# A transformer block on eight cores: stores staged in two places, three weight loads issued later, one statistic and several scalings moved

## The chip, the cores and the metric

The kernel is one program on the 8 cores of one Trainium2 chip. Every core runs the same instructions on its own share of the data, and no data passes between cores. A time is the device time of the slowest core in microseconds (us). Below, PE is TensorE (matrix products), DVE is VectorE, ACT is ScalarE, POOL is GpSimd, SP is SyncE (here it only issues DMA transfers), PSUM is the memory of eight banks that PE writes, and SBUF the working memory.

## The reference, cut to what matters

One layer of a diffusion backbone, on 16 prompts of 256 tokens and 8 latent grids of 2048 tokens, model width 1024, feed-forward width 2816:

```
x = x + 0.5*gt1 * swiglu(rmsnorm(x)*(1+sc1)+sh1, f1_gate, f1_up, f1_down)   # swiglu = (silu(h@gate) * (h@up)) @ down
h = rmsnorm(x)*(1+scm)+shm
qa, ka, va, qb, kb, vb, gates = split(h @ w_in)
y_na  = neighbourhood attention (8 heads, 8x16 window, bias table) + all 256 cached context keys, one softmax
y_swa = window attention (8 query heads, 2 key heads, rotary, sink) + all context keys
merged = sigmoid(g_na)*(y_na @ w_branch_na) + sigmoid(g_swa)*(y_swa @ w_branch_swa)
x = x + gtm * (merged @ w_out)
x = x + 0.5*gt2 * swiglu(rmsnorm(x)*(1+sc2)+sh2, f2_gate, f2_up, f2_down)
y = rmsnorm(x) * norm_final
```

The shifts, scales and gates (sh, sc, gt) come from silu(c) @ w_ada + b_ada. Context tokens attend to their own prompt alone, and their keys and values are outputs as well.

## The kernel before, in words

Each core takes one latent grid (2048 tokens) and two prompts (512 tokens): 2560 tokens in five tiles of 512, numbered 0 to 4, of which tile 4 holds the context. Activations lie feature-major: `xT` holds the residual in float32 as eight chunks of 128 features for each tile, `hT` the normalised input in bfloat16.

A Python list `plan` is written once, and each engine walks through it and emits its own part of every entry. So the order of the plan is the order of the instructions on every engine, and semaphores alone join the engines. The entries that matter here:

- `("sq", n, t, cs)`: ACT squares chunks `cs` of tile t for norm n into `sqb` (line 822). Norm 0 is before the first feed-forward, 1 before the mixers, 2 before the second feed-forward, 3 the final one.
- `("st", n, t)`: the mean over features. For most tiles PE multiplies the eight squared chunks by a matrix of ones, eight matmuls (line 590). For the tiles in the list `ADDED` (line 28), POOL adds the chunks first (line 1150, seven additions) and PE needs one matmul (line 586). ACT then makes the inverse root (lines 831, 833) in `rstd`.
- `("nm", n, t, cs)`: the scaling. DVE writes xT * scale * rstd into the ring `tmpn` of four (line 956; for the final norm line 950, in place), ACT adds the shift and writes `hT` (line 839).
- `gate`, `up`, `dn`: a feed-forward step (g, t) has 256 of the 2816 hidden features for one tile. PE makes gate and up products for two chunks (line 604, four groups of eight matmuls, the quarters q = 0 to 3 of the step), ACT the silu (line 849), DVE the product (line 968). The down product of the step before follows in pieces of 2 matmuls (line 620), two pieces in each quarter, in a ring of three PSUM banks; DVE adds each piece to xT (line 979, called an update here), which also frees its bank.
- `pj`: the projections of the mixers (line 557). "vn" are values of the first attention, "qn" and "kn" its queries and keys, "qs", "ks", "vs" those of the second attention.
- `S`, `PV`, `div`: scores (line 709), exponent (lines 875, 878; DVE adds a bias table first, line 1041), products with the values and the sums (line 751), and POOL's division (line 1161). Scores run three steps ahead of their products. Between the steps of unit c stand the projections for unit c + 1.

The context's values must leave as an output: for tokens 2048 to 2559 ACT copies each of the four vn results to a staging buffer `vst` (line 797) and SP stores it (line 1212). The four buffers lie where `qn` and `kn` number 1 are written next, so DVE waits for the stores (line 998) before the first projection for head pair 1 (line 1005).

POOL's queue issues the weights: `mixer_loads` sends, once the last scaling for norm 1 is done, bias table 0, the second attention's cached keys and values, bias table 1, the second attention's three weights (`w_qs`, `w_ks`, `w_vs`), and the query and key weights for head pair 2. Bias table 2 follows behind the last division of head pair 0.

## Time and profile before

| | |
|---|---|
| time, median of 3 runs | 1928.7 us (1926.91 to 1929.9) |
| the profiled execution | 1928.22 us, its longest span 1926.7 us (core 5) |
| spans of the eight cores | 1917.5 to 1926.7 us |
| busy on core 5: PE, DVE, ACT, POOL | 93%, 63%, 33%, 13% |
| chain that ended last | PE 81%, DVE 5%, issue 5%, DMA 4%, ACT 4%, POOL 1% |

A span runs from a core's first to its last instruction; the device time adds 1.5 us around it. A busy share is a mean over stages that have different limits, and PE's matmuls are pipelined, so that the busy time of one matmul (380 ns) is longer than the step from one to the next. Where an engine waits, a row names what ended the wait. The stages of core 5 are the first feed-forward to about 668 us, the projections of the first attention to 730, first attention to 885, second attention to 1050, gates and output projection to 1300 with a last part at 1321 and 1356, and the second feed-forward to the end.

### The profile page before, as it was taken

Reading aid. Unit: us, or ns where it says so; the run is one execution under the profiler, and the core shown is the slowest. Engines: PE = TensorE matmul, PEld = TensorE weight load, DVE = VectorE, ACT = ScalarE, POOL = GpSimd, SP = SyncE. Lnnn points to the kernel's source line nnn. Section 1 sums busy time; section 2 is a strip of 40 time slices with the busy share of each in tenths; the row PEclk is TensorE's granted clock in tenths of the full one; section 3 lists DMA queues with packets and bytes.
Section 4 is the critical chain, followed back from the end, with each engine's and each line's share of the span. In section 5 each row is a group of like instructions: output and inputs, shape, how many; then the busy total and the mean of one; then the engine's idle time right before and its main releaser. Section 6 shows DMA issues by size and latency. Waiting matters only on the chain.

```text
span 1926.7 us, 30956 instructions; the slowest of 8 cores (1917.5 to 1926.7 us)
## 1 busy us (share of the span) xinstructions
PE 1801.0 (93%) x10116; PEld 816.7 (42%) x10116; DVE 1207.9 (63%) x1710; ACT 642.4 (33%) x943; POOL 253.2 (13%) x256
## 2 busy tenths in 40 slices
PE   2899999999999898998887999999999999999996
PEld 1344444444444343444333444444444444444442
DVE  1387666666667835666775443456776666666689
ACT  2562111111114645774777222235521111111144
POOL 1000000000003200115442000033200000000033
PEclk9899999999999999999998999999999999999998
DMA  9943324333112554242211411071021111111114
GB/s 185 226 93 55 70 41 74 59 55 55 34 34 88 137 113 84 54 87 59 75 56 42 95 19 32 17 197 44 1 55 34 21 25 34 34 34 34 34 45 175
DMA packets 21784, 130.28 MB, mean 68 GB/s; under 512 B 2560, under 2 KB 3968, under 8 KB 12672
## 3 DMA queue, kind: packets, MB, share of 16 engines
q0 software_dynamic: 12672, 74.63, 22.6%
q1 hardware_dynamic: 8960, 53.68, 7.8%
q8 instruction: 89, 1.46, 0.3%
q14 instruction: 63, 0.52, 0.1%
HBM read 178.67 MB, written 23.59 MB: 105 GB/s over the span
## 4 chain that ended last, share of the span: by engine, by line
PE 81%; DVE 5%; issue 5%; DMA 4%; ACT 4%; POOL 1%; another core or an unknown queue 0%; DVEq 0%; ACTq 0%; POOLq 0%; SPq 0%
PE ps L604 37%; PE ps L557 20%; PE ps L620 18%; DMA wslot<-f1w 3%; PE ps L751 2%; PE ps L709 2%; DVE tmpn L1041 1%; ACT sqb L878 1%; DVE xT L979 1%; DMA nv_na<-vst 1%; DVE tmpn L956 1%; PE ps L590 1%; DVE xT L950 1%; PE ps L574 0%; ACT L831 0%
## 5 line engine op out<-in xcount | busy, mean ns | idle before, releaser
L604 PE MATMUL ps<-hT,wslot 128*128 128x512 bf16 x3520 | 840.0, 382 | 15.2 <-DMA wslot<-f1w 7.9
L979 DVE SCALAR_TENSOR_TENSOR xT<-ps,scal,xT 128x512 f32<-128x512 f32 x880 | 619.0, 744 | 196.6 <-PE ps L620 196.0
L604 PEld LDWEIGHTS ps<-hT,wslot 128*128 128x128 bf16 x3520 | 346.0, 98 | 440.0 <-issue 30.8
L620 PE MATMUL ps<-actb,wslot 128*128 128x512 bf16 x1760 | 456.1, 380 | 10.8 <-DVE actb L968 4.2
L849 ACT ACTIVATE sgb<-ps 128x512 f32<-128x512 f32 x220 | 130.9, 595 | 798.7 <-PE ps L604 798.5
L620 PEld LDWEIGHTS ps<-actb,wslot 128*128 128x128 bf16 x1760 | 168.9, 98 | 224.0 <-issue 28.5
L968 DVE TENSOR_TENSOR actb<-ps,sgb 128x512 bf16<-128x512 f32 x220 | 151.8, 690 | 160.4 <-PE ps L604 156.7
L557 PE MATMUL ps<-hT,w_g 128*128 128x512 bf16 x640 | 145.4, 380 | 0.0
L1062 DVE TENSOR_TENSOR tmpn<-ps,tmpn 128x512 f32<-128x512 f32 x80 | 55.3, 692 | 121.6 <-PE ps L557 121.6
L875 ACT ACTIVATE sqb<-tmpn 128x1024 bf16<-128x1024 f32 (+4 forms) x104 | 96.7, 948 | 76.5 <-DVE tmpn L1041 58.8
L839 ACT ACTIVATE hT<-tmpn,scal 128x512 bf16<-128x512 f32 x120 | 83.7, 718 | 90.3 <-DVE tmpn L956 89.9
L956 DVE SCALAR_TENSOR_TENSOR tmpn<-xT,scal,rstd 128x512 f32<-128x512 f32 x120 | 96.2, 823 | 8.7 <-ACT rstd L833 8.5
L822 ACT ACTIVATE sqb<-xT 128x512 bf16<-128x512 f32 x160 | 89.8, 619 | 31.7 <-DMA xT<-x_fm 14.1
L900 ACT ACTIVATE tmpn<-ps 128x512 f32<-128x512 f32 x80 | 47.7, 597 | 155.6 <-PE ps L557 155.6
L557 PEld LDWEIGHTS ps<-hT,w_g 128*128 128x128 bf16 x640 | 62.7, 98 | 76.2 <-issue 1.4
L1161 POOL TENSOR_TENSOR yT<-osb,rstd 128x512 bf16<-128x512 f32 x40 | 52.1, 1302 | 237.0 <-ACT rstd L891 237.0
L751 PE MATMUL ps<-sqb,one 128*64 128x512 bf16 (+12 forms) x688 | 82.9, 280 | 0.0
L878 ACT ACTIVATE sqb<-ps 128x1024 bf16<-128x1024 f32 x80 | 79.3, 1010 | 2.7 <-PE ps L709 2.7
L1150 POOL TENSOR_TENSOR ssum<-ssum,sqb 128x512 f32<-128x512 f32 x60 | 74.9, 1248 | 30.4 <-ACT sqb L822 24.3
L557 PE MATMUL ps<-yT,w_g 128*128 128x512 bf16 x320 | 75.6, 379 | 0.3 <-POOL yT L1161 0.3
L557 PE MATMUL ps<-hT,w_qk 128*128 128x512 bf16 x320 | 73.4, 383 | 2.6 <-ACT sqb L878 2.0
L1092 POOL DMA_DIRECT2D wslot<-f2w x22 | 11.7, 532 | 463.5 <-PE ps L604 327.2
(102 smaller groups left out, 1206.0 us busy)
## 6 DMA issues: line engine op xcount, KB each, us to landing
adas<-w_ada POOLq DMA_DIRECT2D x17, 1024.0 KB, 11.4
wslot<-f1w POOLq DMA_DIRECT2D x11, 1024.0 KB, 9.4
wslot<-f2w POOLq DMA_DIRECT2D x11, 1024.0 KB, 8.1
xT<-x_fm SPq DMA_DIRECT2D x5, 2048.0 KB, 17.5
scrX<-xT SPq DMA_DIRECT2D x5, 2048.0 KB, 7.2
xT<-scrX SPq DMA_DIRECT2D x5, 2048.0 KB, 13.3
csT<-c_cs SPq DMA_DIRECT2D x16, 512.0 KB, 3.8
y_fm<-xT SPq DMA_DIRECT2D x8, 1024.0 KB, 3.9
```

What stands on the lines that cost most here:

```text
L557: mm = e.matmul(out, lhs, rhs, start=(i == 0), stop=(i == n - 1))
L604: mm = e.matmul(banks[u.b], wv[:, c, j * 128:(j + 1) * 128], hT[:, c, tsl(t)], start=(c == 0), stop=(c == 7))
L620: mm = e.matmul(banks[u.b], wdv[:, j, dc * 128:(dc + 1) * 128], actb[k % 3][:, j, :], start=(j == 0), stop=(j == G - 1))
L751: mm = e.matmul(out, values(s, hh, blk) if b == 4 else one64[:], p_tile(s)[:, hh, off:off + n], start=s.first and i == 0, stop=s.final and ...
L822: e.activation(sqb[:, c, :], xT[:, HOME[t], c, :], AF.Square).then_inc(sq_full, 1)
L839: e.activation(hT[:, c, tsl(t)], tmpn[:, i % 4, :], AF.Identity, bias=scal[:, ph, 1, c, kind(t):kind(t) + 1], scale=1.0).then_inc(h_done, 1)
L849: e.activation(sgb[i % 2][:], banks[ug.b], AF.Silu).then_inc(ps_free[ug.b], 1)
L875: e.activation(p_tile(s), l_tile(s), AF.Exp).then_inc(p_full, 1)
L878: e.activation(p_tile(s), s_banks(s), AF.Exp, scale=0.125).then_inc(p_full, 1)
L956: e.scalar_tensor_tensor(tmpn[:, i % 4, :], xT[:, HOME[t], c, :], scal[:, ph, 0, c, kind(t):kind(t) + 1], rstd[:, n % 3, :], ALU.mult, ALU ...
L968: e.tensor_tensor(actb[k % 3][:, j, :], banks[bu.b], sgb[i % 2][:], ALU.mult).then_inc(ps_free[bu.b], 1)
L979: e.scalar_tensor_tensor(xT[:, HOME[t], dc, :], banks[u.b], scal[:, ph, 2, dc, kind(t):kind(t) + 1], xT[:, HOME[t], dc, :], ALU.mult, ALU. ...
```

## The change

Five edits, in the order of the diff. Tile 0 of norm 2 leaves `ADDED`: its mean is made by eight matmuls, without POOL. In the feed-forward steps that scale four chunks for a coming tile (an `nm` entry of three numbers), the scaling of a quarter stands ahead of its two updates and no longer behind them. The mean of tile 4 for norm 1 is taken behind two more value blocks, and its scaling starts one tile later, at the first two value blocks of tile 2. The staging buffers 2 and 3 lie elsewhere (in the space of `yT` for the second attention), and DVE waits for two of the stores ahead of head pair 1 and for the other two ahead of head pair 2; ACT's first copy waits for the spill of all five tiles. The three weights of the second attention are issued behind the weights for head pair 3.

```
-ADDED = [(1, 0), (1, 1), (1, 2)] + [(2, t) for t in range(5)] + [(3, t) for t in range(4)]
+ADDED = [(1, 0), (1, 1), (1, 2)] + [(2, t) for t in range(1, 5)] + [(3, t) for t in range(4)]
...
-            if sq and dc in (0, 2):
-                squares(*sq, range(2 * dc, 2 * dc + 4))
+            at0 = 0 if sq in ADDED else 2
+            if sq and dc in (at0, at0 + 2):
+                squares(*sq, range(2 * (dc - at0), 2 * (dc - at0) + 4))
...
+                if nm and len(nm) == 3:
+                    scale(*nm[:2], range(nm[2] + q, nm[2] + q + 1))
                 n = len(todo) // 4
                 for i, (g1, t1, dc) in enumerate(todo[n * q:n * q + n]):
                     down(ph, g1, t1, dc)
...
-                elif nm and len(nm) == 3:
-                    scale(*nm[:2], range(nm[2] + q, nm[2] + q + 1))
...
             squares(1, 4)
-            norm(1, 4)
         for b in range(4):
             proj("vn", 0, 4 * t + b)
-            if t == 0 and b == 1:
-                norm(1, 3)
-            if t < 2 and b >= 2:
-                scale(1, 3 + t, range(4 * b - 8, 4 * b - 4))
+            if t < 2 and b == 1:
+                norm(1, 3 + t)
+            if t == 0 and b >= 2:
+                scale(1, 3, range(4 * b - 8, 4 * b - 4))
+            if t == 2 and b < 2:
+                scale(1, 4, range(4 * b, 4 * b + 4))
...
-        vst = [put(f"vst{i}", [128, 512], F32, R0 + 56320 + 2048 * i) for i in range(4)]
+        vst = [put(f"vst{i}", [128, 512], F32, R0 + (56320, 58368, 20480, 22528)[i]) for i in range(4)]
...
-                        e.wait_ge(d_spill[4], 16)
+                        for d in d_spill:
+                            e.wait_ge(d, 16)
...
-                        if i == 1 and t == 0:
-                            for d in d_st:
+                        if i in (1, 2) and t == 0:
+                            for d in d_st[2 * i - 2:2 * i]:
                                 e.wait_ge(d, 16)
...
                 bias_load(1)
-                e.dma_start(out=w_qs[:]..., in_=wq_sw).then_inc(d_wsk, 16)
-                e.dma_start(out=w_ks[:]..., in_=wk_sw).then_inc(d_wqn, 16)
-                e.dma_start(out=w_vs[:]..., in_=wv_sw).then_inc(d_wvs, 16)
                 qk_load(2)
...
                         if s.c == 0:
                             qk_load(3)
+                            e.dma_start(out=w_qs[:]..., in_=wq_sw).then_inc(d_wsk, 16)
+                            e.dma_start(out=w_ks[:]..., in_=wk_sw).then_inc(d_wqn, 16)
+                            e.dma_start(out=w_vs[:]..., in_=wv_sw).then_inc(d_wvs, 16)
                         if s.c < 2:
                             bias_load(s.c + 2)
```

The changed kernel's lines stand two or three further down: 559 for 557, 592 for 590, 971 for 968, 982 for 979, 959 for 956, 1101 for 1098.

PE at the start of the mixers, from the second two value blocks of tile 0 on (`w_vn` are the weights of vn, `w_qk` those of qn and kn, `ones_b` the matrix of ones of a mean). Before:

```order
L557 MATMUL ps<-w_vn,hT 128x512 x16
L557 MATMUL ps<-hT,w_qk_68 128x512 x16
L590 MATMUL ps<-sqb,ones_b 128x512 x8
L557 MATMUL ps<-w_vn,hT 128x512 x32
L557 MATMUL ps<-hT,w_qk_68 128x512 x16
```

And now:

```order
L559 MATMUL ps<-w_vn,hT 128x512 x16
L559 MATMUL ps<-hT,w_qk_68 128x512 x16
L559 MATMUL ps<-w_vn,hT 128x512 x16
L592 MATMUL ps<-sqb,ones_b 128x512 x8
L559 MATMUL ps<-w_vn,hT 128x512 x16
L559 MATMUL ps<-hT,w_qk_68 128x512 x16
```

The eight matmuls of tile 4's mean stand behind 16 more matmuls of the values.

DVE in the second feed-forward, the end of the last step ahead of tile 4's first one (`actb` is the product of silu and up, `sgb` the silu, `tmpn` a scaling, `xT` an update). Before:

```order
L968 TENSOR_TENSOR actb_60<-ps,sgb_62 128x512
L979 SCALAR_TENSOR_TENSOR xT<-ps,scal,xT 128x512 x2
L956 SCALAR_TENSOR_TENSOR tmpn<-xT,scal,rstd 128x512
L979 SCALAR_TENSOR_TENSOR xT<-ps,scal,xT 128x512 x2
L968 TENSOR_TENSOR actb_58<-ps,sgb_61 128x512
```

And now:

```order
L971 TENSOR_TENSOR actb_60<-ps,sgb_62 128x512
L959 SCALAR_TENSOR_TENSOR tmpn<-xT,scal,rstd 128x512
L982 SCALAR_TENSOR_TENSOR xT<-ps,scal,xT 128x512 x4
L971 TENSOR_TENSOR actb_58<-ps,sgb_61 128x512
L982 SCALAR_TENSOR_TENSOR xT<-ps,scal,xT 128x512 x4
```

The last scaling stands ahead of two updates that it followed; the same holds for all four quarters of 16 such steps, eight in each feed-forward.

POOL's queue, from the loads behind norm 1 to bias table 2 (`bias_77` and `bias_78` are the two buffers of the bias tables, `w_qk_69` and `w_qk_70` buffers of the query and key weights). Before:

```order
L1098 DMA bias_78<-bias 128x6760
L1127 DMA w_qs<-wq_sw 128x4096
L1128 DMA w_ks<-wk_sw 128x1024
L1129 DMA w_vs<-wv_sw 128x1024
L1095 DMA w_qk_70<-wqk_na 128x2048
L1161 TENSOR_TENSOR yT<-osb,rstd 128x8x4x16 x4
L1161 TENSOR_TENSOR yT<-osb,rstd 128x512
L1095 DMA w_qk_69<-wqk_na 128x2048
L1098 DMA bias_77<-bias 128x6760
```

And now:

```order
L1101 DMA bias_78<-bias 128x6760
L1098 DMA w_qk_70<-wqk_na 128x2048
L1161 TENSOR_TENSOR yT<-osb,rstd 128x8x4x16 x4
L1161 TENSOR_TENSOR yT<-osb,rstd 128x512
L1098 DMA w_qk_69<-wqk_na 128x2048
L1165 DMA w_qs<-wq_sw 128x4096
L1166 DMA w_ks<-wk_sw 128x1024
L1167 DMA w_vs<-wv_sw 128x1024
L1101 DMA bias_77<-bias 128x6760
```

The loads of `w_qs`, `w_ks` and `w_vs` have moved from behind bias table 1 to ahead of bias table 2. In the output projection PE's single matmul of line 586 for tile 0 has become eight of line 592 at the same place, and POOL's seven additions for it are gone.

## Rows read from the trace of the kernel before

**Rows 1.** The page: busy time, share of the span, instructions.

```profile
PE 1801.0 (93%) x10116; PEld 816.7 (42%) x10116; DVE 1207.9 (63%) x1710; ACT 642.4 (33%) x943; POOL 253.2 (13%) x256
```

**Rows 2.** Spans and clocks of two of the cores.

```profile
core 2: 1922.5 us, clock 0.977
...
core 5: 1926.7 us, clock 0.983
```

**Rows 3.** What PE waited for: total us, times, longest us.

```profile
PE ps L709 <- DVE kn L1005: 6.1, 1, 6.1
```

**Rows 4.** Timeline, core 5: start us, us, engine, line, operation, count [idle before, releaser].

```profile
722.85 5.40 SPq L1212 DMA_DIRECT2D nv_na<-vst  x4
...
742.98 0.69 DVE L1005 CAST qn<-ps 128x512 bf16<-128x512 f32 x1 [9.69 <-DMA nv_na<-vst]
...
744.41 0.55 PE L709 MATMUL ps<-qn,kn 64*128 64x192 bf16 x4 [6.06 <-DVE kn L1005]
...
747.61 4.64 PE L557 MATMUL ps<-hT,w_qk 128*128 128x512 bf16 x16
```

**Rows 5.** Stretches of core 5: busy us by engine, PEclk, DMA share, GB/s.

```profile
715.00:720.00 5.00, 5.00 (x25) 2.33 (x24) 0.51 (x2) 1.17 (x2) 0.00 (x0) 1.00 0.99 141
745.00:750.00 5.00, 5.00 (x33) 1.82 (x34) 3.28 (x4) 4.57 (x7) 0.00 (x0) 0.53 0.01 3
790.00:800.00 10.00, 9.77 (x107) 4.71 (x106) 7.05 (x8) 7.76 (x11) 1.34 (x1) 1.00 1.05 170
```

**Rows 6.** Issue to landing of the vst stores, us.

```profile
DMA to landing us min/median/max: 12.7/13.2/15.0
```

**Rows 7.** DMA issues of 785 to 815 us: KB, us to landing.

```profile
bias<-bias POOLq DMA_DIRECT2D x1, 1690.0 KB, 17.3
```

**Rows 8.** Timeline: two issues of bias tables, and a first use.

```profile
700.44 0.53 POOL L1098 DMA_DIRECT2D bias<-bias  x1 [31.26 <-DVE tmpn L956]
...
786.28 0.55 POOL L1098 DMA_DIRECT2D bias<-bias  x1
...
814.37 1.06 DVE L1041 SCALAR_TENSOR_TENSOR tmpn<-ps,bias 128x880 f32<-128x880 f32 x1
```

**Rows 9.** Timeline around tile 4's mean.

```profile
676.62 3.62 PE L557 MATMUL ps<-hT,w_qk 128*128 128x512 bf16 x16
...
683.38 4.27 ACT L822 ACTIVATE sqb<-xT 128x512 bf16<-128x512 f32 x8
684.16 4.22 PE L590 MATMUL ps<-sqb,ones_b 128*128 128x512 bf16 x8 [3.93 <-ACT sqb L822]
688.18 7.12 PE L557 MATMUL ps<-w_vn,hT 128*128 128x512 bf16 x32
```

**Rows 10.** Timeline at the means of tiles 0 and 1 for norm 2.

```profile
1284.56 0.38 PE L586 MATMUL ps<-sqb,ones_b 128*128 128x512 bf16 x1
...
1299.82 1.46 POOL L1150 TENSOR_TENSOR sqb<-ssum,sqb 128x512 bf16<-128x512 f32 x1
...
1301.42 0.38 PE L586 MATMUL ps<-sqb,ones_b 128*128 128x512 bf16 x1 [2.67 <-POOL sqb L1150]
```

**Rows 11.** Timeline where tiles 3 and 4 begin in a feed-forward.

```profile
136.74 0.63 ACT L833 ACTIVATE rstd<-rstd 128x512 f32<-128x512 f32 x1
...
138.19 0.38 PE L604 MATMUL ps<-hT,wslot 128*128 128x512 bf16 x1 [1.19 <-ACT hT L839]
...
1414.77 0.38 PE L604 MATMUL ps<-hT,wslot 128*128 128x512 bf16 x1 [1.43 <-ACT hT L839]
```

**Rows 12.** Timeline in the last steps of the first feed-forward.

```profile
627.30 1.28 ACT L831 ACT_TABLE_LOAD   x1
...
632.60 0.69 DVE L968 TENSOR_TENSOR actb<-ps,sgb 128x512 bf16<-128x512 f32 x1 [1.59 <-ACT sgb L849]
```

**Rows 13.** The page's costliest groups: busy us, mean ns | idle before.

```profile
L956 DVE SCALAR_TENSOR_TENSOR tmpn<-xT,scal,rstd 128x512 f32<-128x512 f32 x120 | 96.2, 823 | 8.7 <-ACT rstd L833 8.5
```

**Rows 14.** Core 2, the same wait as in rows 4.

```profile
739.68 0.37 PE L709 MATMUL ps<-qn,kn 64*128 64x192 bf16 x4 [1.23 <-DVE kn L1005]
```

More of the change, by code:

```diff
@@ L1126, in mixer_loads @@
                 bias_load(1)
-                e.dma_start(out=w_qs[:].rearrange("p k n -> p (k n)"), in_=wq_sw).then_inc(d_wsk, 16)
-                e.dma_start(out=w_ks[:].rearrange("p k n -> p (k n)"), in_=wk_sw).then_inc(d_wqn, 16)
-                e.dma_start(out=w_vs[:].rearrange("p k n -> p (k n)"), in_=wv_sw).then_inc(d_wvs, 16)
                 qk_load(2)
@@ L1164, in pool @@
                             qk_load(3)
+                            e.dma_start(out=w_qs[:].rearrange("p k n -> p (k n)"), in_=wq_sw).then_inc(d_wsk, 16)
+                            e.dma_start(out=w_ks[:].rearrange("p k n -> p (k n)"), in_=wk_sw).then_inc(d_wqn, 16)
+                            e.dma_start(out=w_vs[:].rearrange("p k n -> p (k n)"), in_=wv_sw).then_inc(d_wvs, 16)
                         if s.c < 2:
```

## The prediction, made before the changed kernel ran

> **What bounds the kernel now.** I read the page's first part first: PE is busy 93% of the span, the next engine 63% [rows 1]. So PE's own work is nearly all of the time, and only its idle gaps, the stretches at its lower clock and matmuls added or taken away can move the end. Then I read the cores: the slowest, core 5, has 1926.7 us, and core 2 has 1922.5 [rows 2]. The kernel's time is the slowest core's, so a gap that only some cores have is worth less than its length. Then I read PE's waits and the timeline around each place that the diff touches. The reader is to see four gaps.
>
> First, at the start of the first attention, DVE sits idle for 9.69 us until the stores of `vst` have landed, and PE idles 6.06 us for the kn copy that stands behind it [rows 3, 4]. After that PE runs at a granted clock of 0.53 from 745 to 750, which is mostly the lower level of 1.2 GHz [rows 5], and the 16 projections at 747.61 take 4.64 us [rows 4], where 16 take 3.62 at full clock [rows 9]. Second, PE waits 3.93 us for ACT's squares at tile 4's mean [rows 9]. Third, it waits 2.67 us for POOL's sum of tile 1 in the output projection [rows 10]. Fourth, it waits 1.19 to 1.43 us for the last scaled chunk where tiles 3 and 4 begin in a feed-forward [rows 11].
>
> **The change part by part, on core 5.** All terms are set against the profiled execution: 1928.22 us, 1.5 more than its span of 1926.7. The median of the runs is 1928.7, half a microsecond above it, and I add that at the end.
>
> One full-clock matmul of 512 columns takes (7.12 - 3.62) / 16 = 0.219 us, from 32 against 16 in a row [rows 9].
>
> *Tile 4's mean behind 16 more value matmuls.* ACT starts its eight squares at 683.38 and ends them at 687.65 in either order, as the instructions ahead of them on ACT are the same. PE reaches the mean 16 x 0.219 = 3.5 us later, which fits into the 3.93 us of idle time, and the mean still ends with the last square. Those 16 matmuls are then done where PE idled: -3.5. Bounds: -3.93 (the whole gap), and -2.9 if the one value copy that ACT now makes ahead of the root (about 0.6 us) delays something behind it. What comes late: the scaling of tile 4 on DVE. It ended at 699.7 and released POOL's loads at 700.44 [rows 8]. Now it waits for the first value block of tile 2, and I place its end at 703.1, so the loads start 3.4 us later in time and 6.9 us later against PE's work. Tile 4's `hT` is needed at 715.8, so PE doesn't feel that. Bias table 0 follows its issue by 14.1 to 17.3 us and is needed at about 728, which leaves some 7 us.
>
> *Tile 0 of norm 2 by PE.* One matmul becomes eight, with no gap ahead of it at 1284.56 [rows 10]: +7 x 0.219 = +1.5. POOL's seven additions vanish, but nobody waited for them. Could it shorten the 2.67 us wait? That wait is for tile 1's sum, whose chain (root, scaling of tile 0, squares, seven additions, ended 1301.28) starts at the end of tile 0's mean, as PE's 64 output matmuls do. Both shift together, so the wait stays. Bounds: +1.5, and -1.2 if the wait went as well.
>
> *Scalings ahead of updates.* No instruction is added, and the order changes on DVE alone. At two places (160.51 and 1414.77) PE's 1.43 us are spent on the last scaling, which stood behind two updates of together 1.4 us. It now starts 1.4 us earlier: 2 x -1.35. At 138.19 it gives nothing. There the root ended at 136.74 + 0.63 = 137.37, and the chunk followed it within 0.8 us [rows 11], so ACT's chain ends last: -0.1. In the last steps of the first feed-forward DVE works with hardly a pause. Its one larger pause is 1.59 us for a silu [rows 12], because ACT began its table load at 627.30 only, behind the addition of a shift that waited for a scaling. That scaling now comes 1.3 us earlier, so most of the pause goes, and what DVE gains PE gains later, where it waits for DVE: -1.4 (bounds 0 and -2.5). In the last steps of the second feed-forward DVE fills a 0.3 us pause: -0.2. Sum of this edit: -2.7 - 0.1 - 1.4 - 0.2 = -4.4. Its cost, if the cover is gone: the two updates of a quarter now free their PSUM banks 0.66 us later. By my count from the pitch of a step PE needs the first of them back some 0.9 us after it was free. That is the cover.
>
> *Staging in two places.* DVE now waits for two stores, not four. The four are issued from 722.85 to 728.25, 1.7 us apart [rows 4], and land 12.7 to 15.0 us after issue, 13.2 in the middle [rows 6]. So the second lands at 724.5 + 13.2 = 737.7 in the old frame, where the fourth landed at 742.9. DVE would be ready for the qn copy at 734.5. With two copies of 0.69 us kn is ready at 739.1, where PE stopped at 744.41 - 6.06 = 738.35. So 0.7 us of the gap stays and 5.3 go. Of the lower clock behind the gap I count 1.0 us for the 16 projections (4.64 against 3.62) and 0.5 for the attention matmuls ahead of them, as the clock falls only behind a long gap in this row: 1.5. Together -6.8. Bounds: -3.5 if the second store takes 15.0 us like the slowest and the clock falls all the same; -8.4 if the gap goes whole (6.06) with the most that the stretch of 5 us at 0.53 can have cost (2.35).
>
> *Three weight loads later.* They are 1024, 256 and 256 KB, 1.57 MB, or 9 to 11 us of transfer at 170 or 141 GB/s [rows 5]. They were in the queue while the stores ran. But as the whole batch now starts 6.9 us later against PE's work, the backlog at the first store falls only from about 2.6 to 2.1 MB, so I leave the stores' 13.2 us. At their new place they stand ahead of bias table 2. That was issued at 786.28, landed 17.3 us later at 803.6 [rows 7], and is needed at 814.37 [rows 8]. With 1.57 MB more at 170 GB/s it lands at 812.8, 1.5 us in time. At 141 GB/s it is 0.4 us late. I take 0 (bounds 0 and +3).
>
> Sum on core 5: -3.5 + 1.5 - 4.4 - 6.8 = -13.2, a span of 1913.5. Core 2 has the same gaps but the first, which is 1.23 us there [rows 14]: -3.5 + 1.5 - 4.4 - 1.2 = -7.6, a span of 1914.9. So core 2 or one like it becomes the slowest, and the time is 1914.9 + 1.5 + 0.5 = **1916.9 us**.
>
> **The rivals.**
>
> *A: the stores still hold DVE.* For it: the stores share the transfer engines with the bias tables, which now run later. Against: two stores fewer are waited for. If the second takes 15.0 us or more and the clock falls, core 5 gains 3.5 where I count 6.8: 1926.7 - 9.9 = 1916.8, plus 2.0 = 1918.8, and with a landing 2 us later still, 1920.5. I give it 1920.
>
> *B: the scalings hold up the banks.* The mean of line 956 is 823 ns over 120 [rows 13], and undisturbed ones take 0.74, so POOL's additions beside them cost 120 x 0.083 = 10 us of DVE's time. This now lies ahead of the updates that free the banks, where it lay behind them. The cover of 0.9 us is gone where a scaling takes 1.6. If half of it reaches PE in the late steps, where additions run, that is about +4, and the -1.6 there are lost: 1916.9 + 5.6 = 1922.5. Against: DVE is the bound there anyway, and who waits for whom matters less than DVE's total. The Trainium skill, page "SBUF — State Buffer", section "SBUF: two separate sides", says that a GpSimd operation and a DVE operation with two SBUF inputs take one shared port pair by turns, and that the other fully blocks. By that rule the scaling is the operation that is hit, and an update, with one input in PSUM, isn't, which speaks for B; the trace agrees in that line 956 has 823 ns in the mean against 740 undisturbed [rows 13].
>
> *C: bias table 2 comes late.* At the head of the second unit DVE waits for it, PE behind DVE. To end slower than before by 0.2%, it must eat the 11.8 us gained and 3.9 more. With 1.5 us in hand it would have to land at 831.6, that is 3.98 MB (three loads, table, and 0.5 MB of query and key weights) in 45 us, at 88 GB/s or less. For it: the 2.3 MB of before took 17.9 us with their start-up, 125 GB/s. Against: 170 GB/s was measured in that very stretch, and cores differ by little. It would give 1932.6 and above.
>
> *D: only the gaps in plain sight go.* The gain in the last steps of the first feed-forward is 0, the tail gives nothing, and another gap opens by about 1 us: 1916.9 + 1.6 + 1 = 1919.5.
>
> **How the numbers follow.** Forecast 0.58, A 0.15, B 0.14, D 0.09, C 0.04. The time is the forecast's, 1916.9. The range: down to 1912.5 (core 2 gains part of the clock that it loses as well, and each term lies at its far bound), up to 1922.5, where B ends. That leaves out C, the worst of A and B, and a little below. About 0.2% (3.9 us) is what a measurement of this kernel can tell from no change: faster means below 1924.8, slower above 1932.6. Forecast, A, D and most of B are faster: 0.92. Same takes the rest of B and a mild C: 0.05. Slower is C at full price: 0.03.
>
> **What would show each step.** Tile 4's mean: 16 projections of line 559 where the gap of 3.93 was, and POOL's loads near 704 in time. Norm 2: eight matmuls of line 592 at about 1275, and still a wait of 2.7 us for POOL behind them. Scalings: no wait over 0.3 us where tile 4 begins, one of about 1.2 left where tile 3 begins, and less of the 1.59 us pause on DVE. Staging: DVE waits about 3 us for `vst`, PE less than 1, with no low clock from 735 to 745. Loads: bias table 2 lands 26 to 28 us after its place, DVE without a wait on it. I am wrong if PE has new waits for DVE's updates (B), if DVE waits for the bias table (C), or if the slowest core is one that lost nothing at the first gap and stands above 1916.

## The result, and the profile after

The changed kernel takes 1919.26 us in the median, the kernel before beside it on the same chip 1929.08 us. The ratio is 0.9946, with a 95% interval of 0.9926 to 0.9965. So 0.54% is gained, about 10 us, and 1919.3 stands where 1916.9 was predicted with a range of 1912.5 to 1922.5. On another chip the changed kernel had 1917.0 us (ratio 0.9922, 0.9896 to 0.9948). Executions in which a whole group of cores was slowed are left out everywhere, and as those of the kernel before that stay lie in two groups some 10 us apart, small effects are read against the median of its lower group.

The cores of the profiled execution (1919.95 us), all eight:

```profile
core 0: 1918.4 us, clock 0.984
core 1: 1911.7 us, clock 0.985
core 2: 1914.0 us, clock 0.980
core 3: 1910.3 us, clock 0.981
core 4: 1912.3 us, clock 0.987
core 5: 1909.7 us, clock 0.987
core 6: 1913.4 us, clock 0.979
core 7: 1909.1 us, clock 0.986
```

Core 5, the slowest before, is now among the fastest, and core 0 is last. In the two other executions on this chip cores 4 and 7 were last. So the question is not what core 5 or core 2 gained, but what all cores lost in time and which kind of core is last.

The page of the changed kernel, busy time by engine, answers to [rows 1]:

```profile
PE 1801.0 (94%) x10123; PEld 817.5 (43%) x10123; DVE 1207.0 (63%) x1710; ACT 642.7 (34%) x943; POOL 244.4 (13%) x249
```

PE's share went from 93% to 94%: gaps went, work hardly changed. The timeline of core 0 at the places of [rows 4, 9, 10] (start, duration, what ran, and in brackets the idle time before it and who ended it):

```profile
681.90 4.01 PE L592 MATMUL ps<-sqb,ones_b 128*128 128x512 bf16 x8 [0.48 <-ACT sqb L825]
732.62 0.69 DVE L1008 CAST qn<-ps 128x512 bf16<-128x512 f32 x1 [5.23 <-DMA nv_na<-vst]
734.05 0.37 PE L711 MATMUL ps<-qn,kn 64*128 64x192 bf16 x4 [1.60 <-DVE kn L1008]
1274.79 1.89 PE L592 MATMUL ps<-sqb,ones_b 128*128 128x512 bf16 x8
1293.16 0.59 PE L588 MATMUL ps<-sqb,ones_b 128*128 128x512 bf16 x1 [2.67 <-POOL sqb L1150]
```

Tile 4's mean waits 0.48 us where it waited 3.93. DVE still waits 5.23 us for the stores, and PE 1.60 us for kn. Tile 0 of norm 2 has its eight matmuls at 1274.79, and the wait of 2.67 us for POOL is still there.

To see where the time came from I cut the program at PE's matmuls for the means, which every kernel here has. Each number is the median over the cores on which all these matmuls are in the trace (six of eight), taken from the starts of their rows. The names of the stretches are the times of the marks on core 5 before.

| stretch (us), and what it holds | before | after, the execution above | after, on the other chip |
|---|---|---|---|
| 132 to 604, where tiles 3 and 4 begin | 470.3 (lowest 470.0) | 468.6 (468.6) | 469.9 (468.6) |
| 604 to 672, last steps of the first feed-forward | 67.3 | 65.4 | 65.4 |
| 672 to 1284, projections and attentions | 609.6 | 600.5 | 601.7 |
| 1284 to 1301, tile 0's mean to tile 1's, norm 2 | 16.9 | 18.4 | 18.4 |
| 1301 to 1320, tile 1's mean to tile 2's | 17.8 or 19.0 | 19.3 | 19.3 |
| 1320 to 1390 | 69.5 | 69.9 | 69.9 |
| 1390 to 1847, where tile 4 begins | 457.8 | 456.3 | 456.4 |
| 1847 to 1889, last steps but one | 41.9 | 43.0 | 43.0 |
| 1889 to the end | 38.1 | 37.3 | 36.5 |

Five stretches got shorter, four got longer by together 3.3 to 4.5 us, and the prediction had only 1.5 of these.

The first row needs its lowest value beside the median, for PE waits there for a weight of the first feed-forward on some cores and not on others. Core 0 of the changed kernel:

```profile
192.52 1.02 PE L622 MATMUL ps<-actb,wslot 128*128 128x512 bf16 x4 [1.79 <-DMA wslot<-f1w]
```

Cores 0, 2, 4 and 6 have 1.4 to 1.8 us of this wait and the other four have none. In the kernel before cores 0, 3, 5 and 6 have 1.4 to 1.7. These are the cores that later wait for kn, or wait longest.

### The profile page after: what moved, and what is told of

The parts are those of the page before. It is cut to its first block, busy times and chain, and to the rows that moved or that the text cites. A ratio compares the mean times of both kernels' runs of the same rounds, so it can differ in the third digit from the quotient of the medians.

```text
span 1918.4 us, 30960 instructions; the slowest of 8 cores (1909.1 to 1918.4 us)
## 1 busy us (share of the span) xinstructions
PE 1801.0 (94%) x10123; PEld 817.5 (43%) x10123; DVE 1207.0 (63%) x1710; ACT 642.7 (34%) x943; POOL 244.4 (13%) x249
## 4 chain that ended last, share of the span: by engine, by line
PE 82%; DVE 5%; issue 4%; DMA 4%; ACT 3%; POOL 1%; another core or an unknown queue 0%; DVEq 0%; ACTq 0%; POOLq 0%; SPq 0%
PE ps L606 38%; PE ps L559 20%; PE ps L622 19%; DMA wslot<-f1w 3%; PE ps L753 2%; DVE tmpn L1044 2%; PE ps L711 2%; ACT sqb L881 1%; DVE xT L982 1%; DMA nv_na<-vst 1%; DVE xT L953 1%; PE ps L592 1%; PE ps L576 1%; POOL ssum L1150 0%; DVE osb L1053 0%
## 5 line engine op out<-in xcount | busy, mean ns | idle before, releaser
L1150 POOL TENSOR_TENSOR ssum<-ssum,sqb 128x512 f32<-128x512 f32 x55 | 68.6, 1247 | 25.6 <-ACT sqb L825 19.0
```

## The experiments

Each kernel ran beside the kernel before on the same chip: three chips, four kernels on each (chip 2 is the "other chip" of the table above). Times are medians. The lower group of the kernel before has 21 of 24 executions on chip 1, 8 of 11 on chip 2 and 4 of 15 on chip 3, with medians of 1932.2, 1929.3 and 1929.0 us. The measured ratio, with its interval, is to both groups together, and beside it stands the ratio to the lower group's median. Where kernels on different chips are set against each other, only the latter and the stretches are good for it.

| chip, kernel | us | to the lower group | measured ratio |
|---|---|---|---|
| 1, staging alone | 1925.0 | 0.9962 | 0.9963 (0.9949 to 0.9976) |
| 1, scalings alone | 1929.1 | 0.9984 | 0.9975 (0.9960 to 0.9991) |
| 1, tile 4's mean alone | 1933.9 | 1.0008 | 1.0006 (0.9997 to 1.0016) |
| 1, changed kernel, loads back | 1927.8 | 0.9977 | 0.9968 (0.9950 to 0.9986) |
| 2, changed kernel | 1917.0 | 0.9936 | 0.9922 (0.9896 to 0.9948) |
| 2, same, tile 0 to POOL | 1915.4 | 0.9928 | 0.9913 (0.9887 to 0.9939) |
| 2, same, only the last chunk ahead | 1920.2 | 0.9953 | 0.9938 (0.9911 to 0.9965) |
| 2, same, buffers out of the way | 1916.3 | 0.9933 | 0.9914 (0.9879 to 0.9948) |
| 3, loads alone, its own lower group | 1922.0 | 0.9964 | 0.9981 (0.9944 to 1.0018), both groups |
| 3, buffers out of the way, loads back | 1916.4 | 0.9935 | 0.9878 (0.9843 to 0.9913) |
| 3, three parts mended | 1912.2 | 0.9913 | 0.9856 (0.9825 to 0.9888) |
| 3, same, tile 1's sum by PE | 1909.8 | 0.9901 | 0.9841 (0.9806 to 0.9877) |

### The staging alone

```
-vst at R0 + 56320 + 2048 * i                +vst at R0 + (56320, 58368, 20480, 22528)[i]
-if i == 1 and t == 0: for d in d_st:        +if i in (1, 2) and t == 0: for d in d_st[2*i-2:2*i]:
-e.wait_ge(d_spill[4], 16)                   +for d in d_spill: e.wait_ge(d, 16)   # ahead of ACT's first copy
```

> The kernel before, with the staging split over two places and nothing else. My theory (the sum of the prediction): DVE waits for the second store instead of the fourth, so on cores where PE's gap was 5 to 6 us it goes down to 0 to 2, and with the lower clock behind it such a core gains 5 to 7 us; cores whose gap was 1.2 us gain that at most. The slowest core is then one of the latter kind: 1923 to 1925 us, 4 to 5.5 below the kernel before. Rival (the stores hold DVE all the same, because transfers land one behind the other): the second store lands 13 us and more after its issue, PE keeps 3 us or more of wait for the first kn copy, and the time is 1926 or above. A finding of its own would be if the landing time itself (10 us on some cores, 13 on others in the kernel before) changed.

Measured: ratio 0.9963, 7 us less. PE's wait for kn is 1.07 and 1.35 us on cores 0 and 7 and gone on the others. The stretch from 672 to 1284 has 605.6 us, 4.0 less. The stores' landing stayed at 10 to 14 us. The time went further down than I expected, and the theory holds.

### The scalings alone

```
+if nm and len(nm) == 3: scale(...)     # ahead of the updates of the quarter
 for i, (g1, t1, dc) in enumerate(todo[n * q:n * q + n]): down(...)
-elif nm and len(nm) == 3: scale(...)
```

> The kernel before, with the scalings of four-chunk steps ahead of the updates and nothing else. Theory of the prediction: -2.7 us where tiles 4 begin in the two feed-forwards, -0.1 where tile 3 begins, -1.4 in the last steps of the first feed-forward, -0.2 in the tail: -4.4 in all, 1924.5 us. Theory after the trace of the changed kernel: the two waits of 1.43 us at tile 4 are gone (-2.7), the last steps of the first feed-forward gain 0.5 net, and from the steps with POOL's additions in the second feed-forward comes back about +1 to +2, as an update now stands behind a scaling and PE waits for its bank: 1926.5 to 1928. Told apart by the stretches between the means with one matmul: the first theory has none of them longer than before; the second has 0.3 to 0.6 us more in each of the last three steps of tiles 2 to 4 of the second feed-forward.

Measured: ratio 0.9975, 3 to 5 us less. Both theories had a part. By stretches, against the kernel before: 132 to 604 has 468.6 us at its lowest (-1.4; the medians are 470.3 in both kernels, by the wait for the weight), 604 to 672 has 65.4 (-1.9), 1390 to 1847 has 456.6 (-1.1), and 1889 to the end 36.6 (-1.5, some of it clock). And it costs: 1320 to 1390 has +0.4, 1847 to 1889 has +1.15. The sum is -4.3. Where the cost comes from is seen in the tail of the changed kernel, DVE and PE on core 5:

```profile
1832.75 0.75 DVE L953 SCALAR_TENSOR_TENSOR xT<-xT,prm,rstd 128x512 f32<-128x512 f32 x1 [0.83 <-ACT rstd L836]
1833.42 1.40 DVE L982 SCALAR_TENSOR_TENSOR xT<-ps,scal,xT 128x512 f32<-128x512 f32 x2
1838.30 0.59 PE L622 MATMUL ps<-actb,wslot 128*128 128x512 bf16 x2 [0.20 <-DVE xT L982]
```

The first scaling of a tile waits 0.83 us for the root of a mean that was only just taken, and two updates queue behind it. Behind the updates it found the root ready. The same stretch before, DVE on core 5:

```profile
1848.62 1.41 DVE L979 SCALAR_TENSOR_TENSOR xT<-ps,scal,xT 128x512 f32<-128x512 f32 x2
1851.21 1.41 DVE L979 SCALAR_TENSOR_TENSOR xT<-ps,scal,xT 128x512 f32<-128x512 f32 x2 [1.18 <-PE ps L620]
1852.54 0.74 DVE L950 SCALAR_TENSOR_TENSOR xT<-xT,prm,rstd 128x512 f32<-128x512 f32 x1
```

DVE's idle time of 1.18 us there was free, since it waited for PE. Now it waits for ACT, later it lacks the time, and PE waits for a bank. Set matmul beside matmul against the kernel before, PE falls back, each time at a down product, by 0.37 us at 1838.30 and 0.22 at 1848.88, by 0.37 again at 1859.82 and by 0.22 at 1870.39: that is the whole 1.15. (A delay shows as less idle time than it is, since a matmul's busy time is longer than its step.) The 0.4 behind tile 2's mean is of the same kind: 0.11 and 0.28 at two down products on core 1.

### Tile 4's mean alone

```
-            norm(1, 4)                        # behind 0 value blocks of tile 1
+            if t < 2 and b == 1: norm(1, 3 + t)
+            if t == 2 and b < 2: scale(1, 4, range(4 * b, 4 * b + 4))
```

> The kernel before, with tile 4's mean for the mixers behind two more value blocks, its scaling one tile later, and nothing else. Theory: the wait of 3.93 us of PE goes to 0.4 to 0.5, -3.5 us on every core. POOL's loads (bias tables, and with them the backlog in which the stores run) then start 3.4 us later in time and 6.9 later against PE's work, so the stores see more of the backlog: the wait for the first kn copy could grow. If it doesn't: 1925.2 us. Rival: the gain is handed to that wait, because the stores end when the transfers ahead of them end, and the wait for the kn copy grows from 1.1 to 6 us to 3 to 9 us: 1927 to 1929 us.

Measured: 1.0006, no gain (1.6 us more than the lower group). The rival is right in kind, and too small: it had a wait of 3 to 9 us. The wait at the mean is 0.48 us here as well, but on core 0 the landing of the four stores and PE's wait for kn read:

```profile
DMA to landing us min/median/max: 15.6/20.6/21.6
749.91 0.55 PE L710 MATMUL ps<-qn,kn 64*128 64x192 bf16 x4 [12.69 <-DVE kn L1006]
```

20.6 us where core 5 had 13.2 in [rows 6], and a wait of 12.69 us where it had 6.06 in [rows 3]. POOL's loads start 15.5 us ahead of the first store, not 22.4 as before, so the stores meet 6.9 us more of the backlog. All eight cores have 9.7 to 12.7 us of wait.

### The changed kernel with the three loads back

```
 bias_load(1)
+e.dma_start(out=w_qs...); e.dma_start(out=w_ks...); e.dma_start(out=w_vs...)
 qk_load(2)
```

> The changed kernel, with the three weights of the second attention loaded at their old place (ahead of the weights for head pair 2) and nothing else undone. Theory: the later loads gave nothing by themselves: at the time of the stores (717 to 735 us) there is a backlog in either case, the queues share the engines, and the second store lands 12 to 14 us after its issue as it does now; PE's wait for the first kn copy stays at 0 to 2 us and the time within 1 us of the changed kernel. Rival: without the move the backlog at the stores is 5.7 instead of 4.2 MB, the weights for head pair 2 and the stores come later, the second store lands 15 us or more after its issue, and PE waits 2 us more on every core: the time is 2 to 3 us above the changed kernel.

Measured: 1927.8 us, 0.9968. The stretch from 672 to 1284 has 608.8 us against 601.7 with the loads late, so the move is worth 7 us here, and the ratios to the lower groups differ by 0.0041, 8 us. The rival, with 2 to 3 us, was right in kind and had less than half. The wait for kn is 3.8 to 7.9 us over the eight cores. Core 1, landing and the wait for kn:

```profile
DMA to landing us min/median/max: 16.1/20.4/21.2
742.72 0.55 PE L711 MATMUL ps<-qn,kn 64*128 64x192 bf16 x4 [7.90 <-DVE kn L1008]
```

My theory fell: the landing did not stay at 12 to 14 us.

### The loads alone

```
 bias_load(1)
-e.dma_start(out=w_qs...); e.dma_start(out=w_ks...); e.dma_start(out=w_vs...)
 qk_load(2)
...
     qk_load(3)
+    e.dma_start(out=w_qs...); e.dma_start(out=w_ks...); e.dma_start(out=w_vs...)
```

> The kernel before, with the three weight loads at their later place and nothing else. It is the missing one of four: with tile 4's mean late and the loads early the stores landed 17 to 21 us after their issue, with both late or both early 10 to 14. Theory of the backlog (the stores end when the bytes in the queues ahead of them and beside them have gone; some 5.2 MB including the stores at 175 to 185 GB/s from the first bias load on): that is 28 to 30 us behind the first load, so with the first store 22.4 us behind it the stores land 4 to 7 us after their issue, DVE doesn't wait for them, PE's wait for the first kn copy is 0 on all cores, and this edit alone brings what the split staging alone brought, 5 to 7 us. The prediction's step (the loads' move is worth 0): the stores land after 10 to 13 us, the wait stays at 1.1 to 6 us and the time is the kernel before's.

Measured: on core 0, with no wait of DVE or PE for the stores on any core:

```profile
DMA to landing us min/median/max: 4.9/6.5/8.1
```

The stretch from 672 to 1284 has 603.6 us, 6.0 less than before, and the three executions in the lower group take 1921.6 to 1922.6 us, 7 less than the lower group of the kernel before. The theory of the backlog had a landing of 4 to 7 us and 5 to 7 us of gain, and holds. So the edit that the prediction priced at 0 is by itself worth as much time as the staging, and more in this stretch (6.0 against 4.0 us). The two orders make a table, of this run, the mean alone, and the kernels before and after:

| | three loads early | three loads late |
|---|---|---|
| mean early: loads start 22.4 us ahead of the stores | 10.4 to 13.2 us; wait 1.1 to 6.1 | 3.8 to 6.5 us; wait 0 |
| mean late: 15.5 to 15.7 us ahead | 17.1 to 20.6 us; wait 9.7 to 12.7 | 11.0 to 13.4 us; wait 0 to 2.0 (two stores waited for) |

(The landing is the median of a core's four stores; cores 4 and 5 of the run with the loads alone are left out, see the end.) Each corner differs from its neighbours by 6 to 7.5 us, about the 6.9 us by which the loads start later, and somewhat less than the 9 us that 1.57 MB take at 170 GB/s. The stores end about when the loads ahead of them end. Core 0 with the mean alone, the last of the three loads and the stores (KB each, median us from issue to landing):

```profile
w_vs<-wv_sw POOLq DMA_DIRECT2D x1, 256.0 KB, 38.3
nv_na<-vst SPq DMA_DIRECT2D x4, 256.0 KB, 20.6
```

`w_vs` was issued at 709.32 and landed at 747.6, the last store at 748.4, and `w_qk` behind them at 750.8.

How they share: with the mean late and the loads early, core 0's four stores (1.05 MB) ran from 721.7 to 748.4 us, 39 GB/s, while all transfers of that core made 159 to 202 GB/s (stretch, length, granted clock, DMA share, GB/s):

```profile
720.00:730.00 10.00, 1.00 1.08 159
730.00:740.00 10.00, 0.94 0.99 169
740.00:750.00 10.00, 0.50 0.89 202
```

Over this time the stores had about a fourth of it or less. The Trainium skill, page "DMA: Bandwidth & Descriptors", section "Queues, rings and completion order", says that an engine takes turns between the rows with work at the size of a packet. Turns by packet are no equal share of bytes, and the trace agrees at least in that: 39 of some 165 GB/s.

### The buffers out of the way, with the loads late and early

```
-vst at R0 + (56320, 58368, 20480, 22528)[i]   +vst at R0 + (15360, 17408, 20480, 22528)[i]
-if i in (1, 2) and t == 0:                    +if i == 2 and t == 0:   # for all four stores
```

> The changed kernel, with all four staging buffers away from the queries and keys of head pair 1 (buffers 0 and 1 go to the space of the fourth head pair's result), and DVE waiting for the four stores ahead of head pair 2 only. Theory: the stores have landed 30 us before that, so nobody waits for them; PE's remaining waits for the first kn copy (0.6 to 2.0 us on the later core of each pair, none on the other) go, and with them 1 to 2 us of the slowest core; the stores' landing time stays 10 to 14 us. Rival: on these cores something else is as late (the exponent or the next projections), and the time doesn't move by more than 0.5 us. If the time falls by 3 us or more, DVE's own idle time of 3 to 5 us counted too, which the trace denies so far.

> The changed kernel with the four staging buffers out of the way of head pair 1 (as in the run of that before) and with the three loads back at their early place. Theory: the stores land after 16 to 21 us, as in the run with the loads back, but nobody waits for them, so PE has no wait for the first kn copy and the time is that of the changed kernel with the buffers out of the way, 0.991 of the kernel before. Rival: the long transfer queue hurts someone else (bias table 0 or 1, or the weights for head pair 2, come late), and the time is 2 us and more above that.

Measured: no core waits for kn in either, and the stretch from 672 to 1284 has 599.5 and 599.3 us, against 601.7 in the changed kernel (worst core: 600.0 and 602.8 against 602.9). The times are 1916.3 and 1916.4 us. With the loads back, core 1's stores land as late as with the loads back above:

```profile
DMA to landing us min/median/max: 15.2/19.8/20.7
```

20 us of landing cost nothing where nobody waits. With this placement neither the split wait nor the later loads are needed. The gain over the changed kernel is 0.7 us in the medians, below the 1 to 2 that I expected, and 2.2 in the stretch. With three executions of this kernel (1913.6 to 1916.5) the two don't contradict each other.

### Tile 0's sum back to POOL

```
-ADDED = ... + [(2, t) for t in range(1, 5)] + ...      +ADDED = ... + [(2, t) for t in range(5)] + ...
```

> The changed kernel itself, beside the next three on one chip, as the measure for them. Expected: 0.9946 of the kernel before, within 0.002. It also gives a second set of eight cores for the landing times of the stores: if of the two cores of a pair (0 and 1, 2 and 3, 4 and 5, 6 and 7) the one that is later in time has the slower stores, as in all runs so far, it will be so here; if that was chance, about half of the pairs will break it.

> The changed kernel, with tile 0's sum for norm 2 given back to POOL (one matmul of PE instead of eight) and nothing else. Theory of the prediction: the wait for POOL's sum of tile 1 is 2.67 us in either case, so only the seven matmuls go: -1.5 us, and the stretch from tile 1's mean to tile 2's stays 19.3 us. Theory after the traces: with PE doing tile 0 the next stretch got longer too (17.8 to 19.0 before, 19.3 with the change, 17.8 in the kernel with the scalings alone), so both stretches shrink, 18.4 to 16.9 and 19.3 to 17.8 or 19.0: -1.8 to -3.0 us. A third way: the sum on POOL is late and PE waits more than it saves: 0 or above.

Measured, the changed kernel again: 0.9922 where I expected 0.9946 within 0.002, so a little outside; to the lower group it is 0.9936. In all four pairs the later core has the slower stores.

With tile 0 on POOL: 1915.4 against 1917.0 us, and two stretches shrink: 18.4 to 16.9 and 19.3 to 17.8, together -3.1. The time follows by only half, as it is the last core's; the spans of the eight cores are 2.7 us shorter in the mean. The wait for POOL is 2.67 us in both. What differs is the clock behind it. Core 0 of the changed kernel, the wait and two stretches behind it (stretch, length, busy PE, PEld, DVE, ACT and POOL with their instructions, granted clock, DMA share, GB/s):

```profile
1289.96:1293.16 3.20, 0.53 (x3) 0.06 (x2) 1.83 (x3) 1.44 (x2) 2.90 (x2) 0.95 0.00 0
1293.16:1296.16 3.00, 3.00 (x8) 1.08 (x9) 0.77 (x2) 1.23 (x2) 0.00 (x0) 0.50 0.00 0
1296.16:1299.16 3.00, 3.00 (x15) 1.37 (x14) 0.91 (x2) 2.25 (x3) 0.00 (x0) 0.99 0.00 0
```

And core 3 of the kernel with tile 0 on POOL:

```profile
1284.86:1288.06 3.20, 0.53 (x4) 0.06 (x2) 1.84 (x3) 1.44 (x2) 2.88 (x2) 1.00 0.00 0
1288.06:1291.06 3.00, 3.00 (x14) 1.40 (x15) 0.98 (x2) 1.87 (x3) 0.00 (x0) 1.00 0.00 0
1291.06:1294.06 3.00, 3.00 (x16) 1.35 (x15) 2.08 (x4) 2.99 (x6) 0.00 (x0) 1.00 0.01 3
```

The granted clock is 0.50, the level of 1.2 GHz, for 3 us in the one and 1.00 in the other: 8 matmuls against 14. Both had the same idle time. Before it the one did 8 matmuls for tile 0's mean and 64 of the output projection, the other 1 and 64. But the second is not so on every core. With eight matmuls for tile 0 the clock fell on 15 of the 16 cores of the two profiles of the changed kernel (on core 4 of the first PE waited only 1.47 us, and it stayed at 1.00). With one it fell on cores 2 and 6 of this run (0.74 and 0.69 over the two 3 us behind the wait), and in the kernel before on cores 1, 2 and 5 (0.71 on core 5). So the edit makes the fall the rule where it was the exception; what decides it on a single core stays open.

### Only the last chunk ahead

```
-if nm and len(nm) == 3: scale(...)           +if nm and len(nm) == 3 and nm[2] + q == 7: scale(...)
                                              +elif ...: scale(...)    # others behind the updates
```

> The changed kernel, with only the last chunk's scaling (the eighth) ahead of the updates, the others behind them as before. Theory: the gains at the two tile starts (-1.68 and -1.43 us in the stretches that hold them) come from the last chunk alone and stay; the steps that got longer (+0.38 us behind tile 2's mean in the second feed-forward, +0.57 in each of the two stretches before the last mean) go back: -1 to -1.5 us against the changed kernel, if the last steps of the first feed-forward keep what they won (24.0 to 25.2 us down to 22.8). Rival: there the earlier chunks made the gain, because DVE's pause for the silu came from their order; then 1.4 us come back and the sum is 0.

Measured: 1920.2 against 1917.0 us, slower, where the theory had -1 to -1.5 and the rival 0. The gains at the two tile starts stay, and +0.4 and +1.15 go back as expected. But the last steps of the first feed-forward give back 2.0 us (67.4 against 65.4), where the rival had 1.4, and the end 2.3 (38.8 against 36.5), which neither had. Core 4, PE's waits there:

```profile
643.90 0.59 PE L624 MATMUL ps<-actb,wslot 128*128 128x512 bf16 x2 [0.57 <-DVE xT L984]
660.30 1.21 PE L624 MATMUL ps<-actb,wslot 128*128 128x512 bf16 x3 [2.09 <-DVE actb L973]
```

And the changed kernel at the second of these places, core 5:

```profile
657.05 1.14 PE L622 MATMUL ps<-actb,wslot 128*128 128x512 bf16 x4 [1.44 <-DVE actb L971]
```

So the rival is right in these steps: there the earlier chunks make the gain.

### Three parts mended, and tile 1 by PE

The first takes tile 0's sum back to POOL, has the buffers out of the way, and of the second feed-forward's scalings it puts only those ahead that gave something. The second differs from it in one line.

```
+ahead = nm and len(nm) == 3 and (ph == 0 or nm[2] + q == 7 and g < 2 or nm[:2] == (3, 1))
...
-ADDED = ... + [(2, t) for t in range(5)] + ...     +ADDED = ... + [(2, 0), (2, 2), (2, 3), (2, 4)] + ...
```

> The changed kernel with three of its parts mended: tile 0's sum for norm 2 back on POOL, the four staging buffers out of the way of head pair 1, and in the second feed-forward only the last chunk's scaling for tiles 2 and 4 and those for tile 1 of the final norm ahead of the updates. Theory, from the stretches measured in the single runs: -1.5 and -1.6 us (the matmuls, and the lower clock behind the wait for tile 1's sum), -0.4 and -0.6 (the stretches that the scalings lengthened), -0.9 to -1.3 (the wait for kn on the later cores): -5 us against the changed kernel, 0.990 of the kernel before or 1912 us. Rival: the gains lie on cores that are not the last, or the clock falls elsewhere instead: -2 us or less.

> The run above, and tile 1's sum for norm 2 taken from POOL to PE (eight matmuls instead of one). Theory: PE waits 2.67 us for POOL's sum of tile 1; its squares are done about 3 us before PE arrives, so by PE's own sum the wait is gone and eight matmuls cost 7 x 0.216 = 1.5 us: -1.2 us, with the clock at full speed behind it, as no gap is left. The squares start two chunks later in this order, and ACT has scalings of tile 0 between them, so a wait of up to 2 us for the last squares is the rival: +0.8 us and a lower clock behind it.

Measured: 1909.8 to 1914.5 us (median 1912.2) for the first, 1907.9 to 1911.2 (1909.8) for the second, against 1929.0 in the lower group of the kernel before, and 1917.0 of the changed kernel on chip 2. The first is what was expected (1912). The second gave more than it counted, 2.4 us where 1.2 stood. In the second, core 0:

```profile
1277.65 8.36 PE L562 MATMUL ps<-mT,wo 128*128 128x512 bf16 x37
1285.85 1.89 PE L595 MATMUL ps<-sqb,ones_b 128*128 128x512 bf16 x8
```

There is no wait ahead of tile 1's mean. The stretches 1284 to 1301 and 1301 to 1320 have 14.0 and 19.2 us, 33.2 together, against 35.6 with the sum on POOL and 37.7 in the changed kernel. In the 35.6 the clock behind the wait is low on four of the eight cores; where it wasn't, the two stretches have 34.6. So 1.4 us are the wait less the matmuls, and the rest is the clock. POOL's additions were the wrong side to save on: tile 0's sum is free there, tile 1's is on the path.

## Why the prediction was right, and where it was not

**What bounds the kernel, and tile 4's mean.** PE's gap went from 3.93 to 0.48 us, the -3.5 of the sum. What that edit starts elsewhere, the prediction named (the loads 6.9 us later against PE's work; measured 6.7 to 6.9), and it priced it together with the loads.

**Tile 0 of norm 2: mis-sized.** The wait of 2.67 us stayed and the matmuls cost 1.5, as worked out. The bounds of -1.2 to +1.5 were too low: the lower clock behind the wait adds up to 1.6, so the term measures +3.1 where the clock had been full and +1.9 where it had been low already. It could have been seen, since core 5 had that low clock behind the wait of [rows 10] and cores 0, 3, 4, 6 and 7 had not. I took the stretch behind the wait as given.

**Scalings ahead: right in sum, wrong in parts.** Counted -4.4, measured by stretches -4.3, but as -5.9 and +1.6: that the sum fits is luck. The two tile starts gave 1.1 to 1.4 each, as said. The last steps of the first feed-forward gave 1.9, not 1.4. The tail, counted at -0.2, gave -1.5 and +1.15, and the 0.4 behind tile 2's mean had no term. That is rival B's place with another mechanism: not an additional 0.08 us per scaling beside POOL (line 959 has 817 ns, hardly different from [rows 13]), but the first scaling's wait for the root in front of the updates. A "cover of 0.9 us" was asked of the bank, and not of the root.

**Staging: right mechanism, too large on the cores that decide.** 0.7 us of the gap was to stay; 0.6 to 2.0 us stay on cores 0, 2, 4 and 6. Their stores land 12.0 to 13.4 us after issue, the 13.2 that I had left unchanged. Cores 1, 3, 5 and 7 have nothing left. The lower clock was to go as well, and no stretch from 735 to 745 was to show it. It stayed on cores 0, 2 and 4. Core 0, which before had 0.54 from 742 to 749 (the last three numbers are granted clock, DMA share and GB/s):

```profile
736.00:739.00 3.00, 2.59 (x14) 0.90 (x9) 1.79 (x2) 3.00 (x5) 0.00 (x0) 0.58 0.00 0
```

**Three weight loads: 0 was wrong.** The step "I leave the stores' 13.2 us" came out right (13.0), by luck, because two edits cancel: the mean adds about 7 us to the landing and the loads take them away. As a price of that edit alone 0 is wrong by 6 to 7 us. My sentence on the backlog (2.6 to 2.1 MB at the first store) counted both edits at once, and the split into parts put the whole gain nowhere. Bias table 2 was not late (rival C): core 0 issued it at 777.65, it landed 23.1 us later at 800.8, and its first use is at 804.20. Rival C's own sum has two slips that cancel: 814.37 and 15.7 us make 830.1, not 831.6, and the bytes are 3.83 MB (1.57, 1.73 and 0.52), not 3.98, so its 88 GB/s would be 87.

**Which core is last: the step that failed outright.** I took core 2 for slowest because its first gap was 1.23 us [rows 14]. It had 2.02 us in the changed kernel, and core 0 was last. The size of that gap doesn't belong to a core but to its place in a pair, as the last section shows. The last core is mostly a later one of a pair, which had the large gap and keeps its rest, and which has waited for its weight at 193 us as well. With core 0's own numbers the prediction would have been 1925.7 - 3.5 + 1.5 - 4.4 - about 4.5 (5.21 less 0.7) = 1914.8; it has 1918.4, 3.6 more. By stretches: from 672 to 1284 core 0 went from 610.2 to 605.6 us, 4.6 less where 8.0 were counted, and of the 3.4 that lack 0.9 are the rest of the kn gap. At norm 2 it got 2.9 us longer where 1.5 were counted, which is the clock. Everything else gave about 1.1 more than counted. So 2.5 us of the middle stretch stay unexplained.

The rivals A and D stood nearest in time (1920 and 1919.5), A for half of its reason: the stores still held DVE for 2.7 to 5.6 us.

## What to carry to other kernels

Price an edit by itself as well as in company: the later mean closes its own gap and alone gains nothing, because it moves the loads onto the stores, and an edit that looks like tidying (three loads issued later) was worth 6 to 7 us. A buffer that leaves by a transfer should lie where nothing is written soon; then neither the length of the queue nor the order of the loads matters. When an operation is moved ahead of another, ask not only what the one behind loses by its length but what the first one waits for in its new place, and where PE's work grows ahead of a gap, look at the granted clock behind it.

## What the runs showed of the hardware

**The later core of a pair has the slower transfers.** In 14 profiled executions there are 56 pairs (cores 0 and 1, 2 and 3, 4 and 5, 6 and 7). In 55 the core that was later in time had the longer landing of the stores, by 0.8 to 4.0 us, for instance 13.2 on core 5 against 10.9 on core 4 before. In the one left (cores 4 and 5 of the run with the loads alone) both stores met no queue and had 2.0 and 2.1 us. The Trainium skill, page "HBM Reference", section "Specifications (TRN2)", says that the two cores of a pair share one memory's bandwidth, with about 358 GB/s for each when both stream. The trace has 140 to 180 GB/s in most of these stretches, well below that, so the sharing as stated doesn't account for the difference by itself, and its cause stays open. Nor do the stores come first. The wait for a feed-forward weight at 193 us falls on the same cores: in the kernel before it is 1.4 to 1.7 us on cores 0, 3, 5 and 6 and 0 to 0.4 on the others, and in the changed kernel 1.4 to 1.8 us on cores 0, 2, 4 and 6 and nothing on the others. So such a core is in part later because its transfers are slower, 500 us before the stores.

**A clock of 0.81 on two cores.** In the run with the loads alone, core 4 went through the projections and the first attention at 0.81, and its span is 23 us longer than core 6's (the last three numbers are granted clock, DMA share and GB/s):

```profile
705.00:720.00 15.00, 15.00 (x58) 0.81 1.01 154
750.00:765.00 15.00, 15.00 (x130) 0.81 0.01 3
840.00:855.00 15.00, 15.00 (x142) 0.81 0.86 140
```

Core 6, on the same die:

```profile
750.00:765.00 15.00, 14.36 (x170) 1.00 0.00 1
```

Of the kernel before no trace shows it, but the mean clocks of its upper group, 1938 us and more, agree: mostly two or four cores at 0.96 to 0.97 over the whole span and 10 us or more behind the others (by an estimate from the rows above, 0.19 of 150 us are 0.015 of the span). On chip 3, 11 of 15 executions of the kernel before and 7 of 10 of the run with the loads alone lie there, and none of 14 of the three kernels that also have the late mean; on chips 1 and 2, 6 of 35 of the kernel before. Whether the change keeps a kernel out of it is not shown: those three kernels differ by the staging and the scalings too, and on chip 1 none of 11 executions of the staging alone and the scalings alone lies there either, with the mean as early as before. The Trainium skill, page "TensorE: Matmul & The Clock Gate", section "Seeing it yourself", names a limiter that takes a whole die to 13/16 of the clock. The 0.81 of these rows agrees with that step, the whole die doesn't: core 6 had 1.00 at the same time.
